# The sequence transform by even and odd tokens with half the frequencies, and the gating bias on VectorE

### Which function is being tuned?

```python
D_MODEL, SEQ, HEAD_DIM, N_HEADS, CHUNK = 2048, 512, 128, 4, 128   # batch 1, one layer

def fourier_mixer(z, w):                       # z: 512 tokens x 512
    b, s, _ = z.shape
    zh = z.astype(jnp.float32).reshape(b, s, N_HEADS, HEAD_DIM)
    f = jnp.fft.fft2(zh, axes=(1, 3), norm="ortho").real
    return f.reshape(b, s, D_GROUP).astype(z.dtype) @ w

def spatial_gating_mixer(z, w_s, b_s):         # z: 512 tokens x 1024
    b, s, _ = z.shape
    u, v = jnp.split(jax.nn.gelu(z, approximate=False), 2, axis=-1)
    v = v.reshape(b, s // CHUNK, CHUNK, N_HEADS, HEAD_DIM)
    mixed = jnp.einsum("hpq,bnqhc->bnphc", w_s, v) + b_s.T[None, None, :, :, None]
    return u * mixed.reshape(b, s, D_GROUP)

def reference(x, ...):
    h = rmsnorm(x, mix_norm)
    z = h @ w_in                               # 2048 -> 3584 = 512 fourier, 1024 gating, 1536 conv, 512 pool
    y = concat([fourier_mixer(...), spatial_gating_mixer(...), short_conv_mixer(...), multiscale_pool_mixer(...)])
    x = x + rmsnorm(y per mixer, out_norm) @ w_out
    h = rmsnorm(x, ffn_norm)
    x = x + hierarchical_moe(h, ...)           # 32 experts of 2048 x 768, top 2 for each token
    return rmsnorm(x, final_norm)
```

### What does the change do?

The tokens t are split as even (r = 0) and odd (r = 1). Only the frequencies 0 to 255 are multiplied: the even tokens' sum goes to the left half of the PSUM bank, the odd tokens' sum to the right half. The result for frequency n is their sum, and for n + 256 their difference; VectorE now forms both, in three steps of 256 columns per head, where ScalarE copied 512. The table has 256 columns in place of 512, with its rows in the order of the split; `head_dft` reads every second token. In `mix` the product of a row of ones with the bias row goes away; the bias is loaded on all 128 partitions and VectorE adds it while it reads PSUM, and multiplies by the gate in a second pass in SBUF.

```diff
--- before.py
+++ after.py
@@ -125,7 +125,7 @@
         rows = at(ZD, P)
         junk = at(ZD, D)
         diag = at(ZF, NT, P)
-        dft = at(ZA, 2, NT, T)
+        dft = at(ZA, 2, NT, T // 2)
         dfth = at(CD, 2 * HD)
 
         ab = at(X + 16 * KB, NT, NH, 2 * HD)
@@ -252,8 +252,8 @@
         ab_ps, ab_stored = sem("ab_ps"), sem("ab_stored")
         vq_ps, vq_stored = sem("vq_ps"), sem("vq_stored")
         ws_ps, ws_stored = sem("ws_ps"), sem("ws_stored")
-        ft_ps, ft_stored = sem("ft_ps"), sem("ft_stored")
-        mix_ps, mix_stored = sem("mix_ps"), sem("mix_stored")
+        ft_ps, ft_odd, ft_even, ft_stored = sem("ft_ps"), sem("ft_odd"), sem("ft_even"), sem("ft_stored")
+        mix_ps, mix_biased, mix_stored = sem("mix_ps"), sem("mix_biased"), sem("mix_stored")
         pooled, pool_ps, pool_stored = sem("pooled"), sem("pool_ps"), sem("pool_stored")
         conv_ready = sem("conv_ready")
         yf_ps, yf_stored = sem("yf_ps"), sem("yf_stored")
@@ -310,13 +310,13 @@
             x_columns(2, x_landed)
             x_columns(3, x_landed)
             raw_unit(2)
-            sp.dma_start(dft, dft_seq.rearrange("c (t p) n -> p c t n", p=P)).then_inc(dft_landed, 16)
+            sp.dma_start(dft, dft_seq.rearrange("c t p n -> p c t n")).then_inc(dft_landed, 16)
             sp.dma_start(wf, w_fourier[0].rearrange("(k p) n -> p k n", p=P)).then_inc(wf_landed, 16)
             for u in range(3, 13):
                 raw_unit(u)
             sp.wait_ge(ft_ps, NH)
             sp.dma_start(ws_raw, w_spatial[0].rearrange("h p q -> p h q")).then_inc(mixw_landed, 16)
-            sp.dma_start(bsp[0:1], b_spatial).then_inc(mixw_landed, 16)
+            sp.dma_start(bsp, b_spatial.to_broadcast([P, NH, P])).then_inc(mixw_landed, 16)
             sp.dma_start(wp, w_pool[0].rearrange("g c d -> c g d")).then_inc(mixw_landed, 16)
             for u in range(13, 35):
                 raw_unit(u)
@@ -512,17 +512,9 @@
             ae.wait_ge(x_sq, NT)
             a.activation(stat[:, 4:8], stat[:, 0:4], ACT.Sqrt, bias=eps, scale=1.0 / D).then_inc(x_rms, 1)
 
-            def store_ft(h):
-                ae.wait_ge(ft_ps, h + 1)
-                a.activation(fT[:, h, :], ps[:, (0, 1, 4, 5)[h], :], ACT.Copy).then_inc(ft_stored, 1)
-
-            store_ft(0)
-            store_ft(1)
             for h in range(NH):
                 ae.wait_ge(z_stored, NH + h + 1)
                 a.activation(z_v[:, h, :], z_v[:, h, :], ACT.Gelu).then_inc(v_gelu, 1)
-            store_ft(2)
-            store_ft(3)
             for h in range(NH):
                 ae.wait_ge(vq_ps, h + 1)
                 a.activation(vq[:, h].rearrange("p n c -> p (n c)"), ps[:, (6, 7, 4, 5)[h], :], ACT.Copy)\
@@ -704,20 +696,25 @@
             w_in_unit(3)
 
 
+            z_parity = z_four.rearrange("p h (a i r) -> p h a i r", a=2, r=2)
+
             def head_dft(s):
                 if s >= 2:
                     pe.wait_ge(ab_stored, s - 1)
                 for h in range(NH):
                     c = (h % 2) * 2 * HD
-                    mm = t_.matmul(ps[:, 2 * (s % 2) + h // 2, c:c + 2 * HD], z_four[:, h, s * P:(s + 1) * P], dfth,
+                    mm = t_.matmul(ps[:, 2 * (s % 2) + h // 2, c:c + 2 * HD], z_parity[:, h, s // 2, :, s % 2], dfth,
                                    start=True, stop=True)
                 mm.then_inc(ab_ps, 1)
 
             def seq_dft(h, bank):
-                for c in (0, 1):
-                    for s in range(NT):
-                        mm = t_.matmul(ps[:, bank, :], ab[:, s, h, c * HD:(c + 1) * HD], dft[:, c, s, :],
-                                       start=(c == 0 and s == 0), stop=(c == 1 and s == NT - 1))
+                for r in (0, 1):
+                    half = ps[:, bank, r * (T // 2):(r + 1) * (T // 2)]
+                    for c in (0, 1):
+                        for a in (0, 1):
+                            s = 2 * a + r
+                            mm = t_.matmul(half, ab[:, s, h, c * HD:(c + 1) * HD], dft[:, c, s, :],
+                                           start=(c == 0 and a == 0), stop=(c == 1 and a == 1))
                 mm.then_inc(ft_ps, 1)
 
             def transpose_v(h, bank):
@@ -735,11 +732,8 @@
             def mix(h):
                 pe.wait_ge(yf_stored, h + 1)
                 pe.wait_ge(vq_stored, h + 1)
-                mm = t_.matmul(ps[:, h, :].rearrange("p (n q) -> p n q", n=NT), ones[0:1, :],
-                               bsp[0:1, h:h + 1, :].to_broadcast([1, NT, P]), start=True, stop=False)
                 for n in range(NT):
-                    mm = t_.matmul(ps[:, h, n * P:(n + 1) * P], vq[:, h, n, :], wsT[:, h, :],
-                                   start=False, stop=(n == NT - 1))
+                    mm = t_.matmul(ps[:, h, n * P:(n + 1) * P], vq[:, h, n, :], wsT[:, h, :], start=True, stop=True)
                 mm.then_inc(mix_ps, 1)
 
             def mean_square(nth, bank):
@@ -803,7 +797,7 @@
                 mix(h)
             w_in_unit(15)
 
-            pe.wait_ge(mix_stored, NH)
+            pe.wait_ge(mix_biased, NH)
             w_in_unit(16)
             w_in_unit(17)
             pe.wait_ge(consts, 5)
@@ -1095,6 +1089,16 @@
                 v.tensor_copy(ab[:, s].rearrange("p (a b) c -> p a (b c)", a=2), ps[:, bank:bank + 2, :])\
                     .then_inc(ab_stored, 1)
 
+            def store_ft(h):
+                ve.wait_ge(ft_ps, h + 1)
+                bank = (0, 1, 4, 5)[h]
+                v.tensor_copy(fT[:, h, T // 2:], ps[:, bank, T // 2:]).then_inc(ft_odd, 1)
+                ve.wait_ge(ft_odd, h + 1)
+                v.tensor_tensor(fT[:, h, 0:T // 2], ps[:, bank, 0:T // 2], fT[:, h, T // 2:], ALU.add).then_inc(ft_even, 1)
+                ve.wait_ge(ft_even, h + 1)
+                v.tensor_tensor(fT[:, h, T // 2:], ps[:, bank, 0:T // 2], fT[:, h, T // 2:], ALU.subtract)\
+                    .then_inc(ft_stored, 1)
+
             split_high(6)
             store_ab(0)
             store_ab(1)
@@ -1102,8 +1106,12 @@
             store_ab(2)
             store_ab(3)
             split_high(8)
+            store_ft(0)
+            store_ft(1)
             store_z(1)
             split_high(9)
+            store_ft(2)
+            store_ft(3)
 
             split_high(10)
             split_high(11)
@@ -1118,8 +1126,13 @@
             split_high(16)
             for h in range(NH):
                 ve.wait_ge(mix_ps, h + 1)
+                by_chunk = ps[:, h, :].rearrange("p (n q) -> p n q", n=NT)
+                v.tensor_tensor(yT[:, 4 + h, :].rearrange("p (n q) -> p n q", n=NT), by_chunk,
+                                bsp[:, h:h + 1, :].to_broadcast([P, NT, P]), ALU.add).then_inc(mix_biased, 1)
+            for h in range(NH):
+                ve.wait_ge(mix_biased, h + 1)
                 ve.wait_ge(u_gelu, h + 1)
-                v.tensor_tensor(yT[:, 4 + h, :], ps[:, h, :], z_u[:, h, :], ALU.mult).then_inc(mix_stored, 1)
+                v.tensor_tensor(yT[:, 4 + h, :], yT[:, 4 + h, :], z_u[:, h, :], ALU.mult).then_inc(mix_stored, 1)
             store_z(3)
             split_high(17)
 
@@ -1461,7 +1474,8 @@
 def tables():
 
     n = np.arange(T)
-    seq = 2 * np.pi * (np.outer(n, n) % T) / T
+    rows = n.reshape(2, P, 2).transpose(0, 2, 1).reshape(NT, P)
+    seq = 2 * np.pi * (np.multiply.outer(rows, n[:T // 2]) % T) / T
     m = np.arange(HD)
     head = 2 * np.pi * (np.outer(m, m) % HD) / HD
     scale = 1.0 / np.sqrt(T * HD)
```

### What did one profiled run look like?

One profiled execution on the slowest core, in us unless ns is written; L12 is line 12 of the kernel. 1 busy time (PEld: TensorE's weight loads), 2 busy tenths in 40 slices (PEclk: granted clock), 3 DMA queues, 4 the chain that ended last, 5 costly groups with the idle time before them and its releaser, 6 DMA issues.

```text
span 2109.0 us, 21050 instructions
## 1 busy us (share of the span) xinstructions
PE 1914.9 (91%) x9593; PEld 1082.5 (51%) x9593; DVE 578.9 (27%) x776; ACT 176.2 (8%) x251; POOL 239.5 (11%) x91
## 2 busy tenths in 40 slices
PE   7799999989995999999989999898998989899995
PEld 6677678867883444443444444344443444434342
DVE  3211164831113222222223222222222222222224
ACT  1201100100110000000000000000000000000002
POOL 3222344524320000000000000000000000000000
PEclk9899999999997999989999999999999999999998
DMA  7212222244327999999999999999999999999993
GB/s 263 73 52 86 66 68 87 94 152 170 113 100 321 428 430 429 429 430 429 430 429 431 428 430 428 430 431 429 429 429 429 429 430 429 429 428 426 429 426 134
DMA packets 67980, 681.91 MB, mean 323 GB/s; under 512 B 10225, under 2 KB 11441, under 8 KB 41650
## 3 DMA queue, kind: packets, MB, share of 16 engines
q1 hardware_dynamic: 65026, 671.95, 76.5%
q0 software_dynamic: 2304, 8.39, 1.0%
q10 hardware_dynamic: 560, 0.21, 0.0%
HBM read 680.52 MB, written 8.39 MB: 327 GB/s over the span
## 4 chain that ended last, share of the span: by engine, by line
PE 58%; DMA 35%; DVE 3%; POOL 1%; SPq 1%; issue 1%; ACT 0%; ACTq 0%; DVEq 0%; POOLq 0%
DMA region_rest<-in_w_gate 21%; PE banks L948 20%; PE banks L665 13%; DMA region_h<-in_w_gate 8%; PE banks L837 7%; PE banks L967 6%; PE banks L939 4%; DMA region_rest<-in_w_up 3%; DMA region_w<-in_w_gate 2%; DMA region_rest<-in_w_down 1%; PE banks L719 1%; PE banks L926 1%; PE banks L915 1%; POOL split_w L419 1%; DVE region_rest L1140 1%
## 5 line engine op out<-in xcount | busy, mean ns | idle before, releaser
L948 PE MATMUL banks<-region_rest,region_w 128*64 128x384 f32 x2432 | 414.0, 494 | 51.5 <-DMA region_rest<-in_w_gate 35.8
L948 PEld LDWEIGHTS banks<-region_rest,region_w 128*64 128x64 f32 x2432 | 177.1, 138 | 280.1 <-issue 203.2
L1370 DVE TENSOR_TENSOR region_x<-banks,region_x 128x1024 f32<-128x1024 f32 x128 | 150.9, 1220 | 595.4 <-PE banks L939 595.2
L665 PE MATMUL banks<-split_h,split_w 128*128 128x512 f32 x896 | 290.9, 401 | 5.7 <-POOL split_w L423 4.6
L967 PE MATMUL banks<-region_rest,region_w 128*64 128x512 f32 x960 | 237.7, 652 | 20.9 <-DVE region_w L1395 12.4
L419 POOL TENSOR_TENSOR split_w<-region_rest,split_w 128x2048 fp32r<-128x2048 f32 x43 | 200.5, 4663 | 371.5 <-DVE split_w L1051 371.5
L665 PEld LDWEIGHTS banks<-split_h,split_w 128*128 128x128 f32 x896 | 171.3, 191 | 44.1 <-issue 8.5
L665 PE MATMUL banks<-split_w 128*128 128x512 f32 x448 | 176.8, 395 | 0.0
L837 PE MATMUL banks<-split_w,split_h 128*128 128x512 f32 x512 | 161.9, 398 | 12.8 <-POOL split_w L419 12.1
L464 POOL DMA_INDIRECT region_h<-x_rows,region_rest x16 | 16.0, 1000 | 1282.7 <-PE banks L926 1265.0
L967 PEld LDWEIGHTS banks<-region_rest,region_w 128*64 128x64 f32 x960 | 72.8, 150 | 172.5 <-issue 140.2
(11 more groups left out here) (191 smaller groups left out, 1171.8 us busy)
## 6 DMA issues: line engine op xcount, KB each, us to landing
region_rest<-in_w_down SPq DMA_DIRECT2D x40, 3072.0 KB, 30.9
region_rest<-in_w_gate SPq DMA_DIRECT2D x39, 3072.0 KB, 30.9
region_rest<-in_w_up SPq DMA_DIRECT2D x37, 3072.0 KB, 31.0
region_w<-in_w_up SPq DMA_DIRECT2D x14, 3072.0 KB, 29.9
region_h<-in_w_up SPq DMA_DIRECT2D x13, 3072.0 KB, 29.9
region_h<-in_w_gate SPq DMA_DIRECT2D x13, 3072.0 KB, 31.4
region_w<-in_w_gate SPq DMA_DIRECT2D x12, 3072.0 KB, 30.9
region_h<-in_w_down SPq DMA_DIRECT2D x12, 3072.0 KB, 30.5
```

The costliest lines, as they stand in the source:

```text
L665: mm = t_.matmul(ps[:, 4 * (c % 2) + m, :], w[s][:, kk, cols_m], h[:, k, :], start=(k == 0 and w is w_hi and h is h_hi), stop=(k == KT - 1 ...
L948: mm = t_.matmul(ps[h * SLOTS:(h + 1) * SLOTS, u, 0:HF], hTe[:, k, :], ring_gu[slot][:, kk, h * HF:(h + 1) * HF], start=(k == 0), stop=(k ...
L1370: v.tensor_tensor(tile, ps[:, 2 + 2 * c:4 + 2 * c, :], tile, ALU.add).then_inc(comb_added, 1)
```

### How fast was the old version?

| What | Value |
|---|---|
| median of three runs | 2111.09 us |
| profiled execution, its own time | 2111.15 us |
| its span | 2109.0 us |
| TensorE busy | 1914.9 us (91%) |
| VectorE, ScalarE, GpSimd busy | 578.9, 176.2, 239.5 us |
| mean granted TensorE clock | 0.948 of full speed |
| products of `seq_dft` (line 719) | 64 records, 27.8 us busy |
| bias products of `mix` (line 738) | 8 records, 5.5 us busy |
| one unit of the projection in the chain | 10.9 us |

### Faster or slower?

New time over old: 0.9895, so faster.

The kernel after takes 2085.73 us (median of 4 runs, 2085.16 to 2086.21), beside 2110.27 us for the runs of before taken with it: 24.5 us less, ratio 0.9895 with a 95% interval of 0.9881 to 0.9908. The kernel before spreads widely: over all its 36 runs in this study it took 2103.09 to 2112.64 us, with a median of 2108.25. Against that median the gain is 22.5 us. The profiled execution of after took 2085.16 us, its span is 2083.4 us.

What follows compares the result with a forecast made beforehand. TensorE was taken to set the pace. Transform 13.7 us and bias products 4.2 us made 17.9; an even chance of up to 5 us more from the clock gave 20 us in all: 2091 us, range 2085 to 2097.

Steps and rivals of the forecast that it cites:

- the transform over the tokens has half the columns: In the token transform: two blocks of 32 records at 256 columns take 13.8 us in place of 27.5, saving 13.7 us.
- TensorE sets the pace there, and the gain goes through: Between 100 and 280 us TensorE's products run back to back, so time removed there moves all later stages forward.
- Reading every second token costs nothing: In the small channel transform: strided reading of every second token was expected not to slow it; slowness was the risk.
- The slow outcome of the prediction: Strided reading slows the small transform and the halved clock spreads over three projection units: 33 us lost against 18 won.
- VectorE's added work does not show: Twelve combining steps, 5 us, and four bias adds of 0.69 us on VectorE should stay hidden behind TensorE.
- the tight place: Unit 10's weights wait for the last head's results: 7 us of work after the last product, under unit 9's 10.9 us.
- The four bias products go: 4.2 us.: In the gating stage: four bias products at 1.05 us each, at the full clock, are removed, saving 4.2 us.
- If the fall goes with the stage, up to 5 us more; an even chance.: In the gating stage the granted clock fell to half; if that fall disappears, up to 5 us more are saved.
- the half of the fall that was left out: Part of the gating stage's possible 5 us clock saving, not counted because the prediction gave it an even chance.

### Why was the prediction right, and where its terms were off?

The prediction was 2091 us, in a range of 2085 to 2097; the measured 2085.73 us lies at its lower end, 0.7 us inside. The gain is 24.5 us where 20 was expected. A unit below is 48 products of the input projection, 10.9 us at the full clock, and the gating stage is `mix`.

**The main cause, as forecast: the transform over the tokens has half the columns.** Each of its two blocks went from 13.73 to 6.91 us, 13.64 us in all, where 13.7 was predicted. With this half of the change alone, and the bias product kept, the kernel took 2093.73 us, 14.4 less than before. The other half alone, the bias on VectorE, took 2099.37 us, 8.7 less. Together that is 23.1 us, beside 22.4 us from the same runs of before (2108.11) to 2085.73: the two halves add up. The Trainium skill, in FP8 and Floating Point Precision, section TensorE Precision Notes, says that a true 32-bit product makes four passes through the array; this trace agrees, since a product of 512 columns holds 0.86 us of the chain, and four times 512 columns at the 2.4 GHz of the granted clock of 1.00 make 0.853 us.

**TensorE sets the pace there, and the gain goes through.** Right. Unit 15, right behind the gating stage, ends 23.6 us earlier, the experts start 24.5 us earlier, and the span is 25.6 us shorter.

**Reading every second token costs nothing.** Right: the channel transform's blocks take 3.45 us in both traces. The slow outcome of the prediction, 2126 us, needed this to be slow and the halved clock to spread over three units; neither came.

**VectorE's added work does not show.** Right in its outcome. Combining the sums of even and odd tokens takes 5.1 us, as estimated, and the weights of unit 10, the tight place, are ready 3.7 us before unit 9 ends. One cost was left out: the multiplication by the gate, now from SBUF, takes 6.3 us for four in place of 2.8. It stays hidden because TensorE waits only for the bias adds, and unit 15 alone gives 10.9 us.

**"The four bias products go: 4.2 us."** Mis-sized. At the full clock the gating stage took 8.56 us before (in a second trace of the unchanged kernel) and takes 3.57 after, 4.99 us less. Only 4 x 0.86 = 3.44 us of that are the products' columns. The other 1.56 us are the eight changes between a product of one row and one of 128 rows, about 0.2 us each: with the bias product fed by 128 rows, at the same length and place, the stage took 7.00 us. Half of those changes lie in the products behind, whose 1.09 us per head the prediction carried over to the new kernel; they take 0.89. The Trainium skill, in TensorEngine Tiling (Array Packing), section Key Properties, states that a change of tiling mode drains TensorE. If a one-row product stands in another mode than one of 128 rows, that rule makes the extra a matter of the change and not of each product. With each one-row product issued three times the trace agrees: 0.19 us is paid once for the three (2.77 against 2.58 us). That the mode changes here, and that the 0.19 us are its drain, no run shows.

**"If the fall goes with the stage, up to 5 us more; an even chance."** This was the largest open term. Its size was right: where the fall came it cost 4.8 us (2.9 in the stage, 1.9 in the unit behind it). That the term was there at all was partly luck. The fall belongs to executions and not only to kernels: two traces of the same kernel before show it once with the fall (2111.15 us) and once without (2106.95 us), and the prediction had only the one with it. In this stage the fall goes with the one-row products. Four traces have them there, two of them with a fall; four have none, and none falls. The sharpest pair: three one-row products per head brought the clock to 0.50 and took 2124.16 us, three of 128 rows kept it at 1.00 through a stage of 13.9 us and took 2110.82. TensorE was busy without a gap in both. Each kernel but the one before has a single trace, so that the stage never loses its clock without the one row is not shown. Nor does the pair tell the fewer rows apart from the changes between one row and 128 that come with them; but three one-row products in place of one added no change, and the stretch at the halved clock grew from about 10 us to about 24.

The Trainium skill, in TensorE: Matmul & The Clock Gate, section What's actually happening, says that a monitor sets the clock by how busy the array has been, in a window that does not begin anew with a kernel. The two traces of one kernel agree with a state that is not set by the kernel's own start: the same products at the same place kept 1.00 in one and not in the other. The pair of one row and 128 rows shows that "busy" is not just having an instruction under way.

**The sum.** At the full clock the transform gives 13.64 us and the gating stage 4.99 us, 18.6 us together, and 4.8 us more come where the clock of the kernel before would have fallen: 18.6 to 23.4 us. Measured were 24.5 us against the four runs of before beside it, and 22.5 us against the median of all 36 runs of before (2108.25 us). How many of its runs have the fall can only be estimated. Three kernels with the old transform and no one-row products did better beside before than the full clock explains. With the bias on VectorE the gain was 8.7 us where the stage gives 4.99, with a bias product of 128 rows 5.1 where it gives 1.56, and with three such products per head the loss was 2.5 where the stage is 5.3 longer: 2.8 to 3.7 us each. If all of that is the 4.8 us of the fall, and if they never have it themselves, it came in some 60 to 80% of the runs of before, as an estimate. That stays open: each of the three differences is known to about 2 us, and the clock falls in the output projection too, in places that differ between executions. The trace of before without the fall in the stage has 0.94 granted from 500 to 560 us, 3.6 us lost; the one with it has 1.00 there and 0.91 from 600 to 620 us, 1.8 us lost. So the 4.2 us between those two executions are not the stage's 4.8 us alone. Of the 4.5 us by which the gain of 24.5 passed the 20 expected, the bias term makes 0.8 and the half of the fall that was left out at most 2.4; the rest is no more than the spread of before.

### What carries over to other kernels?

Here a product with one row of weights cost the time of its columns like one with 128 rows, and more besides: about 0.2 us at each change to it and back, and in some executions a halved clock, which then also slowed the work behind it. The bias that had to be broadcast was cheaper on the engine that empties PSUM anyway (8.7 us), as that engine is off the path; kept on TensorE, as a product of the identity with the bias on all partitions, it was 5.1 us cheaper for four products, 1.56 us of it at the changes. And before a fall of the clock in one trace goes into a sum, a second trace of the same kernel tells whether it is always there: here it was in one of two.

### What did the runs show of the hardware that was not expected?

**The array can be busy all the time and still lose its clock.** Through the stage with three one-row products TensorE shows 2.00 us busy in each 2 us, and the granted clock is 0.50 from 262 to 282 us. Its twin with 128 rows keeps 1.00, though its weights are zero off the diagonal, so that both forms have 128 weights other than zero. What differs is the number of rows that carry data, and the changes to one row and back.

Products of 128 rows had a fall behind them too, where they have few columns. The routing's products have 36 columns and stand between units of the output projection in blocks of 32 records. In the kernel after, which has no one-row products in its gating stage, one such block and the windows behind it show:

```profile
577.15 3.65 PE L868 MATMUL banks<-region_rest 128*128 128x36 f32 x32
580.00:582.00 2.00, 2.00 (x12) 1.71 (x12) 0.31 (x1) 0.00 (x0) 2.00 (x1) 0.72 0.00 0
582.00:584.00 2.00, 2.00 (x7) 1.51 (x5) 0.00 (x0) 0.00 (x0) 1.26 (x1) 0.50 0.00 0
```

The blocks of the same length at 479 and 528 us in the same trace were followed by 1.00.

**A VectorE multiplication with both operands in SBUF is held up while GpSimd works.** In the kernel after, the four multiplications of 128 x 512 took from 677 to 2325 ns, each with the same shape. VectorE and GpSimd in the timeline:

```profile
242.79 4.58 POOL L419 TENSOR_TENSOR split_w<-region_rest,split_w 128x2048 fp32r<-128x2048 f32 x1 [13.25 <-DVE split_w L1045]
247.32 3.46 POOL L444 TENSOR_TENSOR region_rest<-region_rest 128x512 f32<-128x512 f32 x2
```

```profile
245.60 6.33 DVE L1135 TENSOR_TENSOR region_x<-region_x,region_rest 128x512 f32<-128x512 f32 x4
```

The four run from 245.60 to 251.93 us, and GpSimd is at work until 250.78. GpSimd's two operations of line 444 took 3.46 us, where they took 2.60 in the kernel before. With the bias moved alone the same four took 678 to 2327 ns; the old form, with one operand in PSUM, took 691 to 693 ns each, three of the four while GpSimd worked. The Trainium skill, in SBUF — State Buffer, section SBUF: two separate sides, says that a VectorE operation with two SBUF inputs and a GpSimd operation that reads SBUF take turns on a shared pair of ports, each for its whole length. The trace agrees in that both engines took longer where both read SBUF alone.
